# The last layer norm of a two-layer trunk: scale and shift of three quarters moved from VectorE to TensorE and ScalarE

## The diff under test

Three of the four halves, (t, half) = (0,0), (0,1) and (1,1), get their `scale` from TensorE: the bank is first filled with a matmul of a single row, ones times the bias row (`shift`), and then a 128x128 diagonal matrix that holds 1/std times `z` is added (`scaled`). ScalarE makes the two diagonal matrices and copies the three banks to `x_tok`. Both matmuls are float32 with 512 columns. VectorE does the four `gain` passes in a row, the second tile's variance after the second of them, and the `scale` of (1,0) last. The other three norms keep their arithmetic; in the second layer norm (n = 1), the only other use of this function, the second tile's variance stands ahead of the first tile's `scale`.

```diff
--- before.py
+++ after.py
@@ -406,6 +406,10 @@
         fold_bias = z_flat[:, at:at + 2 * KT * NR].rearrange("p (l k n) -> p l k n", l=2, k=KT)
         fold = (fold_bias, w_router)
 
+        last_scale = silu_a.rearrange("p (t n) -> p t n", t=TT)
+        last_gained, last_scale_ready, last_ps, last_out = gn_gated, y_ready, yT_ps, yT_high
+        last_from = 2 * HR
+
         block = ctx.enter_context(nc.Block())
 
 
@@ -522,7 +526,10 @@
             for t in range(TT):
                 for half in range(2):
                     cols = slice(half * BANK, (half + 1) * BANK)
-                    sp.wait_ge(x_ready, 4 + 2 * t + half + 1)
+                    if (t, half) == (1, 0):
+                        sp.wait_ge(x_ready, 4 + 1)
+                    else:
+                        sp.wait_ge(last_out, last_from + t + half + 1)
                     sp.dma_start(out.rearrange("a (t p) n -> p (a t) n", p=P)[:, t, cols],
                                  x_tok[:, t, cols]).then_inc(out_stored, 16)
             sp.wait_ge(out_stored, 16 * 2 * TT)
@@ -1058,6 +1065,28 @@
 
 
 
+            def last_norm():
+
+                def shift(t, half):
+                    mm(ps[:, 2 * t + half, :], cst[0:1, C_ONES:C_ONES + P],
+                       ln_rows[0:1, 1, half * BANK:(half + 1) * BANK], start=True, stop=False)
+
+                def scaled(t, half):
+                    pe.wait_ge(last_gained, last_from + 2 * t + half + 1)
+                    pe.wait_ge(last_scale_ready, last_from + t + 1)
+                    mm(ps[:, 2 * t + half, :], last_scale[:, t, :], z[:, t, half * BANK:(half + 1) * BANK],
+                       start=False, stop=True).then_inc(last_ps, 1)
+
+                pe.wait_ge(ln_in, 16 * 4)
+                pe.wait_ge(ln_stats, 2 * 3 + 1)
+                shift(0, 0)
+                shift(0, 1)
+                pe.wait_ge(last_gained, last_from + 1)
+                shift(1, 1)
+                scaled(0, 0)
+                scaled(0, 1)
+                scaled(1, 1)
+
             pe.wait_ge(pool_const, 2)
             for _ in range(KEEP_BUSY):
                 last = mm(ps[:, 7, 0:2 * P], ones, tri_ones[:, :], start=True, stop=True)
@@ -1087,6 +1116,7 @@
             mixture(0, lambda slot: len(range(slot, RET_UNITS, RET_RING)) if slot < RET_RING else 0)
             attention()
             mixture(1, lambda slot: SWA_LOADS[(slot - SWA_SLOT) % RING])
+            last_norm()
 
 
         @block.scalar
@@ -1371,6 +1401,22 @@
             scale_rows(1)
             mixture(1)
 
+            def last_scale_of(t):
+
+                act.wait_ge(ln_rstd, 2 * 3 + t + 1)
+                af(last_scale[:, t, :], ident, ACT.Copy, scale=rstd[:, t:t + 1]).then_inc(last_scale_ready, 1)
+
+            def last_rows(t, half):
+
+                act.wait_ge(last_ps, last_from + t + half + 1)
+                af(x_tok[:, t, half * BANK:(half + 1) * BANK], ps[:, 2 * t + half, :], ACT.Copy).then_inc(last_out, 1)
+
+            last_scale_of(0)
+            last_rows(0, 0)
+            last_scale_of(1)
+            last_rows(0, 1)
+            last_rows(1, 1)
+
 
         @block.vector
         def _(dve):
@@ -1641,11 +1687,19 @@
 
                 variance(0)
                 dve.wait_ge(ln_in, 16 * (n + 1))
+                if n == 3:
+                    for i in range(2 * TT):
+                        gain(i // 2, i % 2).then_inc(last_gained, 1)
+                        if i == 1:
+                            variance(1)
+                    dve.wait_ge(last_gained, last_from + 3)
+                    scale(1, 0)
+                    return
                 gain(0, 0)
                 then(gain(0, 1))
+                variance(1)
                 scale(0, 0)
                 scale(0, 1)
-                variance(1)
                 low(0)
                 gain(1, 0)
                 then(gain(1, 1))
```

## What the kernel has to compute

```python
def layer_norm(x, gain, bias):
    xf = x.astype(jnp.float32)
    mu = jnp.mean(xf, axis=-1, keepdims=True)
    xc = xf - mu
    var = jnp.mean(jnp.square(xc), axis=-1, keepdims=True)
    return (xc * lax.rsqrt(var + LN_EPS) * gain + bias).astype(x.dtype)
...
        ffn = hier_moe(x, moe_w_group[i], moe_b_group[i], moe_w_router[i], moe_b_router[i],
                       moe_w_in[i], moe_w_out[i])
        x = layer_norm(DEEPNORM_ALPHA * x + ffn, ln_gain[i, 1], ln_bias[i, 1])
```

## The kernel as it stood

| what | before |
|---|---|
| device time, median of 3 (lowest to highest) | 559.41 us (558.08 to 560.11) |
| device time of the profiled execution | 557.8 us |
| its span | 555.9 us |
| PE, busy share of the span | 95% |
| DVE, busy share | 53% |
| ACT, busy share | 36% |
| last matmul of the kernel ends | 545.35 us |
| last `scale` on DVE ends | 553.42 us |
| ScalarE's copy of one 128x512 bank out of PSUM (L1278), mean | 597 ns |
| store of one half, issue to landing, median | 2.0 us |

### One profiled run, no edit

One profiled execution on the slowest core, in us unless ns is written; L12 is line 12 of the kernel. 1 busy time (PEld: TensorE's weight loads), 2 busy tenths in 40 slices (PEclk: granted clock), 3 DMA queues, 4 the chain that ended last, 5 costly groups with the idle time before them and its releaser, 6 DMA issues.

```text
span 555.9 us, 7377 instructions
## 1 busy us (share of the span) xinstructions
PE 525.7 (95%) x2697; PEld 341.8 (61%) x2697; DVE 293.1 (53%) x541; ACT 202.4 (36%) x352; POOL 55.8 (10%) x62
## 2 busy tenths in 40 slices
PE   8999999999999998999998897999999999998892
PEld 4899789798777887443333336876687533433330
DVE  2867658648628568522231228699767532232217
ACT  3563344344435444621121123367643421111112
POOL 0300000000000003070000025000003070000001
PEclk9999999999999998999999998999997999999996
DMA  8999644445435574499999999993350399999952
GB/s 284 404 414 420 242 143 157 155 152 166 162 126 179 200 252 174 170 424 421 422 419 422 421 422 271 240 379 152 100 203 1 106 425 420 422 422 421 419 241 75
DMA packets 23316, 153.53 MB, mean 276 GB/s; under 512 B 2976, under 2 KB 3264, under 8 KB 5360
## 3 DMA queue, kind: packets, MB, share of 16 engines
q1 hardware_dynamic: 21808, 145.62, 68.4%
q0 software_dynamic: 1040, 6.26, 3.1%
q10 hardware_dynamic: 432, 1.18, 0.7%
HBM read 152.00 MB, written 1.05 MB: 275 GB/s over the span
## 4 chain that ended last, share of the span: by engine, by line
PE 79%; DMA 9%; DVE 5%; POOL 2%; issue 2%; ACT 2%; SPq 0%; DVEq 0%; ACTq 0%
PE ps L812 17%; PE ps L620 14%; PE ps L557 8%; PE ps L834 8%; PE ps L919 5%; PE ps L686 4%; DMA ring_low<-in_w_moe_in 4%; DMA ring_low<-in_w_swa_kv 4%; PE ps L845 3%; PE ps L697 3%; PE ps L741 3%; PE ps L1003 2%; PE ps L769 2%; POOL swa_parts L2087 1%; PE ps L594 1%
## 5 line engine op out<-in xcount | busy, mean ns | idle before, releaser
L1391 DVE TENSOR_TENSOR ret_parts<-ring_low,ret_parts 128x1024 fp32r<-128x1024 f32 x61 | 74.5, 1224 | 62.9 <-ACT ret_parts L1108 62.7
L812 PE MATMUL ps<-ring_low,moe_work 128*64 128x512 f32 x400 | 100.3, 595 | 6.4 <-ACT moe_work L1245 2.7
L1108 ACT ACTIVATE ret_parts<-ring_low 128x1024 fp32r<-128x1024 f32 x61 | 64.5, 1059 | 93.5 <-PE ps L620 50.6
L620 PE MATMUL ps<-ret_parts 128*128 128x512 f32 x336 | 78.8, 394 | 0.0
L620 PEld LDWEIGHTS ps<-ret_parts 128*128 128x128 f32 x336 | 62.9, 188 | 14.0 <-issue 1.0
L812 PEld LDWEIGHTS ps<-ring_low,moe_work 128*64 128x64 f32 x400 | 32.0, 137 | 62.9 <-issue 62.0
L1811 DVE TENSOR_TENSOR moe_parts<-ps,moe_parts 128x512 fp32r<-128x512 f32 x32 | 22.1, 691 | 75.4 <-ACT moe_parts L1278 75.4
L1278 ACT ACTIVATE moe_parts<-ps 128x512 fp32r<-128x512 f32 x32 | 19.1, 597 | 112.9 <-PE ps L834 112.9
L557 PE MATMUL ps<-ret_parts 128*128 128x256 f32 x384 | 46.7, 284 | 0.0
L2029 POOL TENSOR_TENSOR rstd<-var_eps,minus_half 128x1 f32<-128x1 f32 x16 | 12.0, 748 | 346.1 <-DVE var_eps L1521 148.4
L557 PEld LDWEIGHTS ps<-ret_parts 128*128 128x128 f32 x384 | 46.3, 192 | 0.1
(11 more groups left out here) (243 smaller groups left out, 667.7 us busy)
## 6 DMA issues: line engine op xcount, KB each, us to landing
ring_low<-in_w_moe_in SPq DMA_DIRECT2D x50, 1024.0 KB, 16.0
ring_low<-in_w_ret_in SPq DMA_DIRECT2D x22, 1024.0 KB, 11.9
ring_low<-in_w_moe_out SPq DMA_DIRECT2D x22, 1024.0 KB, 16.0
ring_high<-in_w_moe_in SPq DMA_DIRECT2D x14, 1024.0 KB, 14.9
ring_high<-in_w_moe_out SPq DMA_DIRECT2D x10, 1024.0 KB, 14.6
ring_low<-in_w_ret_out SPq DMA_DIRECT2D x8, 1024.0 KB, 4.9
ln_rows<-in_ln_rows POOLq DMA_DIRECT2D x4, 1024.0 KB, 13.3
ring_low<-in_w_swa_in SPq DMA_DIRECT2D x3, 1024.0 KB, 20.9
```

The lines of the kernel that those rows point to most:

```text
L620: last = mm(ps[:, vg_bank(h, j, t), :], xT_parts[:, a, 2 * i + k, t * P:(t + 1) * P], w[:, b, k, :], start=(i == 0 and k == 0 and n == 0), ...
L812: last = mm(ps[e * SLOTS:(e + 1) * SLOTS, 4 + i % 2, :], xsT[:, i % 2, half * KT // 2 + k, e * SLOTS:(e + 1) * SLOTS], w[e][:, k, :], star ...
L1108: af(w_parts[:, p % SPLIT_BUFS, 0, :], ring_low[:, u % RET_RING, p % 2 * PIECE:(p % 2 + 1) * PIECE], ACT.Copy).then_inc(w_high, 1)
L1391: tt(w_parts[:, b, 1, :], ring_low[:, u % RET_RING, p % 2 * PIECE:(p % 2 + 1) * PIECE], w_parts[:, b, 0, :].bitcast(F32), ALU.subtract).th ...
```

## On the chip

The kernel now needs 0.69% more time.

The changed kernel takes 563.25 us (median of 7 runs, 561.78 to 564.73) against 559.41 us before (7 runs, 557.98 to 560.26). The ratio is 1.0069, 95% interval 1.0048 to 1.0091: 3.8 us slower, clear of the spread.

The account below looks back on a forecast made before the run. VectorE bounded the kernel where the change acts; afterwards TensorE's six matmuls would set the end. To 559.4 us before came about 2.5 us lost, with the clock low at first and returning on the way: 561.9 us, range 559.4 to 565.0 us.

Parts of the forecast that it names:

- VectorE ends 1.9 us earlier, but TensorE sets the end.: End of kernel: VectorE drops three passes and ends near 551.5 us, 1.9 us earlier; the end passes to TensorE's six matmuls.
- A float32 matmul of 512 columns costs 0.86 us however few rows it has.: Three shift and three scaled matmuls on TensorE: each occupies it for 0.86 us at the full clock, 5.2 us together.
- At the full clock 0.4 us is lost.: Kernel end at 2.4 GHz: matmuls from 547.85 to 553.0 us, pipeline 0.2, copy 0.6, about 553.9 us; 0.4 us lost.
- The clock falls close to 547 us, before the new matmuls can start.: TensorE, idle from 545.35 us: granted clock falls from 2.4 to 1.2 GHz close to 547 us, before the new matmuls.
- After an idle stretch it fell at 342.6 us and was back only at 349 us.: Mid-kernel precedent: clock fell at 342.6 us, back only at 349 us, though TensorE had work from 342.3 us.
- The clock returns on the way, which leaves 2.5 us lost.: During the six matmuls: the clock was expected to return on the way, leaving about 2.5 us lost: 561.9 us.
- the 5.6 us forecast for a clock that is low throughout: Kernel end at 1.2 GHz throughout: six matmuls take an estimated 10.3 us and the end comes 5.6 us later.
- The shifts may keep 2.4 GHz, as the fall is on record only where TensorE stays idle: Rival, kernel end: shifts keep or quickly regain 2.4 GHz and stores overlap, 559.8 us; chance of within 0.5% 0.52.
- Asking for the second variance sooner is worth nothing.: Second variance requested earlier: worth nothing, as GpSimd's answer is not what the end waits for.

## Looking back

### Why the prediction was right, and what it sized wrong

The main cause: six float32 matmuls in series on TensorE replaced three VectorE passes at the very end, and most of them ran at 1.2 GHz. A variant of the changed kernel had 20 extra matmuls, which keep TensorE busy ahead of the six, and shifts (the three matmuls that fill the banks with the bias) of all 128 rows instead of one. Its clock stayed at 2.4 GHz and it was 0.26% slower than the kernel before (interval 0.13 to 0.40%), against 0.69% (0.48 to 0.91%) for the change as made. The two intervals do not meet. The difference of the two ratios, 0.43% or about 2.4 us, is the clock, and 0.26% or about 1.5 us is the longer path. In the profiled executions the time from the start of the last scatter matmuls to the end of the span grew by 4.05 us; 3.0 of these are the clock and 1.0 the path.

- **"VectorE ends 1.9 us earlier, but TensorE sets the end."** Right. VectorE's last pass ended 7.02 us after the start of the last scatter matmuls against 9.26 us before, and the end of the chain of waits holds only the six matmuls and the last copy.
- **"A float32 matmul of 512 columns costs 0.86 us however few rows it has."** Right: three single-row shifts took 2.81 us and three full-row ones 2.81 us, both at 2.4 GHz. The Trainium skill, in "TensorE: Matmul & The Clock Gate", section "Why this matters for your kernels", puts a single matmul of 32 rows at the same time as one of 128; the trace agrees for one row.
- **"At the full clock 0.4 us is lost."** Mis-sized: with the clock at 2.4 GHz throughout, the profiled end came 1.0 us later. The forecast sum had the six matmuls without a gap. ScalarE made the second diagonal matrix only after the first copy, and with that order turned round the last copy ended 0.45 us sooner. The first shift also began 0.3 us after the first variance did, where 0.2 had been taken.
- **"The clock falls close to 547 us, before the new matmuls can start."** Wrong for the profiled execution, though not for every one. It outlasted the idle stretch there and fell near 550.16 us, with TensorE wholly busy on single-row matmuls. In the variant with shifts of 128 rows and no extra matmuls it fell at 547.2 us, while TensorE was idle. The Trainium skill says on the same page, under "HAM oscillation — how this bites in real kernels", that a long wait between two bursts of matmuls makes the next burst start cold. Of two executions with the same 2.60 us of idleness, that of the full-row shifts agrees, as its first matmul already ran at half the clock; that of the changed kernel does not, as its first two microseconds of matmuls ran at the full clock.
- **"After an idle stretch it fell at 342.6 us and was back only at 349 us."** Slightly misread: the clock fell at about 342.15 us, before TensorE had work again at 342.29 us, and was low for 6.8 us. That was not the only case on record: the kernel before also lost its clock for 3.4 us from 212.44 us and for 6.8 us from 420.66 us.
- **"The clock returns on the way, which leaves 2.5 us lost."** This term was too small, and no sum stood behind it; 3.8 us were lost. In the profiled execution the clock came back 0.16 us before the last matmul ended, so the return saved almost nothing. What kept the loss below the 5.6 us forecast for a clock that is low throughout was that it fell late: of 8.9 us of matmul time the first 2.0 ran at 2.4 GHz and 6.8 at 1.2 GHz. That the total lay within the range is therefore in part luck. A return in time does happen: with the extra matmuls and single-row shifts the clock was low for 3.4 us only.
- **"The shifts may keep 2.4 GHz, as the fall is on record only where TensorE stays idle"**, the way to the other side. It fell. With 20 extra matmuls, which left TensorE idle for 0.40 us only, the clock was still lost 3.8 us after the single-row shifts began, and the kernel was 0.56% slower (0.37 to 0.75%). The same kernel with shifts of 128 rows kept it. The premise did not hold in the kernel before either: both falls at 212.44 and 420.66 us came while TensorE was busy with matmuls of 20 columns. In the profiled executions neither cure was enough alone; the idle stretch and the single rows each can lose the clock.
- **"Asking for the second variance sooner is worth nothing."** Right: alone it measured a ratio of 0.9996 (0.9982 to 1.0010).

What stays open: how much of the timed loss the idle stretch makes and how much the single rows. The moment of the fall differs between executions, only one execution of each kernel was profiled, and the intervals of the kernels with one of the two cures overlap that of the changed kernel and that of the kernel with both. That the single rows lose the clock rests on one profiled execution with them against two without them (the one with both cures, and the same with ScalarE's order turned round), all three with the 20 extra matmuls.

### What to carry to other kernels

Before work is moved from a bounded engine to an idle one at the end of a kernel, add up the new series of operations by itself: here three passes of 0.71 us became six matmuls of 0.86 us, which lost even at the full clock. Price TensorE after a wait at half its clock unless a trace shows otherwise, and do not count on matmuls with one row to hold the clock: here they did not. When results arrive closer together, look at the order of the stores too: three stores of half a tile close together took back 0.45 us in the one profiled execution. Sending the half that was ready first ahead of the others was not tried.

### What was not expected of the hardware

- With TensorE busy for 100% of the time from 548 to 551 us in the kernel that had the extra matmuls and single-row shifts, the granted clock fell to 0.5 at about 551.32 us, one microsecond into the full-row matmuls that followed. With 128-row shifts in the same place it stayed at 1.00 throughout. The kernel before lost the clock in the same way at 212.44 us, with TensorE busy since 210.50 us on matmuls of 20 columns.
- The same idle stretch of 2.6 us lost the clock while it lasted in one execution (at 547.2 us, full-row shifts) and not in another (single-row shifts, fall at 550.16 us). After the last matmul of all the clock fell 1.6 us later in the kernel before and 3.8 us later in the kernel that differs from it only in when it asks for the second variance.
- Once low, the clock stayed low for 6.8 us in the changed kernel, and for 6.8 us with full-row shifts (547.24 to 554.08 us), although TensorE was busy without a gap for the last 6.0 us of that. With the extra matmuls and single-row shifts it stayed low for 3.4 us (551.32 to 554.73 us).
